# A decoder step on eight cores: head of the last stage, rows of the third gate, order of gate transfers, ScalarE table loads

### What is the reference?

```python
# end of rwkv7_branch
mean = jnp.mean(y, axis=-1, keepdims=True)
var = jnp.mean(jnp.square(y - mean), axis=-1, keepdims=True)
y = (y - mean) * lax.rsqrt(var + LNX_EPS) * lnx_w + lnx_b
y = y + jnp.sum(r * k * r_k, axis=-1, keepdims=True) * v     # the "bonus"
y = y.reshape(B, T, D_A) * g
# layer
merged = jax.nn.sigmoid(g_a) * (y_a @ w_o_a) + jax.nn.sigmoid(g_b) * (y_b @ w_o_b)
x = x + merged @ w_out
x = x + 0.5 * swiglu_ffn(x, ffn2_norm, ffn2_wg, ffn2_wu, ffn2_wd)
```

### What does the change do?

`bsel` is loaded in `mix` and kept. The scale, the bonus and the gate g are folded: `bonus` becomes (bonus + lnb) * g and g becomes g * lnw on VectorE during mixing, so that the head of `finish` multiplies by g once and adds the bonus once. The third gate gets rows of its own instead of a part of `cum`, and is computed as soon as its products are done. The small matrix comes back behind the fifth gate slice, and the two early slices are sent for after gate slice 11. The products of x with the identity that start the sums of `out` stand right behind the transposition of `merged`. For three steps one slice less is converted ahead of the step. Tables of ScalarE are loaded by hand, ahead of the waits, in all three parts (the calls in `front` and `mix` that are left out here are of the form shown).

```diff
@@ -105,6 +105,20 @@
+class Tables:
+
+    SETS = {ACT.Ln: "log", ACT.Exp: "exp", ACT.Tanh: "exp", ACT.Sigmoid: "sigmoid", ACT.Silu: "silu", ACT.Sqrt: "sqrt"}
+
+    def __init__(self, nc):
+        self.nc, self.now = nc, None
+
+    def load(self, func):
+
+        if self.SETS[func] != self.now:
+            self.nc.scalar.preload_act_table(func)
+            self.now = self.SETS[func]
+
+
@@ -1520,27 +1537,34 @@
+        table = C["tables"].load
         for kind, n in order:
...
             if kind == "root":
+                table(ACT.Ln)
                 R.wait(act, "norm")
                 nc.scalar.activation(halves(rs), R.wide("norm"), ACT.Ln, scale=1.0 / D, bias=C["eps"]).then_inc(root_logged, 1)
+                table(ACT.Exp)
                 act.wait_ge(root_logged, 1)
...
             if kind == "fss_root":
+                table(ACT.Ln)
                 act.wait_ge(kk_normed, n + 1)
                 out(("fss", n), halves(roots[:, n]), R.wide(("fss", n)), ACT.Ln, scale=1.0 / DH, bias=C["eps"])
+                table(ACT.Exp)
...
@@ -1986,6 +2020,8 @@
         sp.dma_start(self.spill_s.rearrange("h s t -> s h t"), self.gram_s[:, 0]).then_inc(self.as_out, 16)
+
+    def sp_sample_back(self, sp):
         sp.wait_ge(self.as_out, 16)
@@ -2230,9 +2266,9 @@
     for i in range(3 * FT):
-        gates += [("gate", i, 1.0)] + ([("gate_out", i // 4, 0.1)] if i in (3, 7) else [])
+        gates += [("gate", i, 1.0)] + ([("gate_out", i // 4, 0.1)] if i % 4 == 3 else [])
     middle = [step[:2] for step in weave(inverse, pages, gates) if step[0]]
-    middle += [("unpack", 0), ("gate_out", 2), ("unpack", 1)]
+    middle += [("unpack", 0), ("unpack", 1)]
@@ -2272,19 +2308,33 @@
         order = mix_order()
+        folded = sem("folded")
+
+        def fold(dve):
+
+            column = lambda n: C["pars"][:, PCOL[n]:PCOL[n] + FT, None].broadcast_to([P, FT, NAR])
+            nc.vector.tensor_tensor(B["bonus"], B["bonus"], column("lnb"), ALU.add).then_inc(folded, 1)
+            dve.wait_ge(folded, 1)
+            nc.vector.tensor_tensor(B["bonus"], B["bonus"], B["g"], ALU.mult).then_inc(folded, 1)
+            dve.wait_ge(folded, 2)
+            nc.vector.tensor_tensor(B["g"], B["g"], column("lnw"), ALU.mult).then_inc(folded, 1)
         block = ctx.enter_context(nc.Block())
...
             sp.dma_start(rw.s_sample[:], a["state"]).then_inc(rw.s_in, 16)
+            sp.dma_start(B["bsel"], a["bsel"]).then_inc(B["bsel_in"], 16)
             sp.wait_ge(fs.vn_mm, 1)
...
             rw.sp_sample_in(sp)
-            prefetch(sp, range(STREAM_AHEAD))
             for i in range(gates.SLOTS, 4 * FT):
                 gates.load(sp, i)
+                if i == gates.SLOTS:
+                    rw.sp_sample_back(sp)
+                if i == 3 * gates.SLOTS - 1:
+                    prefetch(sp, range(STREAM_AHEAD))
             rw.sp_sample_out(sp)
@@ -2366,9 +2421,9 @@
                 if step == "gate_out":
-                    if n == 2:
-                        act.wait_ge(rw.x_turned, 1)
                     gates.act(act, n)
+                    if n == FT - 1:
+                        C["tables"].load(ACT.Sqrt)
                 if step == "fp_vt":
@@ -2432,11 +2487,11 @@
-def gate_places(nc, B, place):
+def gate_places(nc, B, place, third):
...
     last = B["cum"].rearrange("p f n -> p (f n)")[0:NAR, 0:2 * 512].rearrange("p (g n) -> p g n", g=2)
-    return [first[:, 0], first[:, 1], last[:, 0], last[:, 1]]
+    return [first[:, 0], first[:, 1], third[:], last[:, 1]]
@@ -2549,15 +2604,16 @@
-    def products(self, out, i, piece, hi, lo, start, stop):
+    def products(self, out, i, piece, hi, lo, start, stop, shared=False):
         high, low = self.hi[:, i % HIGH_DEPTH, piece], self.lo[:, i % LOW_DEPTH, piece]
-        self.nc.tensor.matmul(out, hi, high, start=start, stop=False)
-        self.nc.tensor.matmul(out, hi, low, start=False, stop=False)
-        return self.nc.tensor.matmul(out, lo, high, start=False, stop=stop)
+        self.nc.tensor.matmul(out, hi, high, start=start, stop=False, skip_group_check=shared)
+        self.nc.tensor.matmul(out, hi, low, start=False, stop=False, skip_group_check=shared)
+        return self.nc.tensor.matmul(out, lo, high, start=False, stop=stop, skip_group_check=shared)
 INSIDE = {("mean", 0): -2, ("var", 0): 1, ("hn_t", 0): 2, ("hn_t", 1): 1}
+SOONER = {("o", 1): 1, ("out", 1): 1, ("hn_t", 1): 1}
@@ -2600,7 +2656,7 @@
         stream.split_buffers(ctx, place)
-        bsel, ident = sb("bsel", [P, P]), B["ident"]
+        bsel, ident = B["bsel"], B["ident"]
         y, yb, x, par, gain = B["y"], B["yb"], B["x_own"], C["par"], C["gain"]("n3")
@@ -2646,7 +2702,7 @@
             for name, n, units in steps:
-                upto = (units[-1] + 1 if units else at_of[name, n]) + LOW_DEPTH - 1
+                upto = (units[-1] + 1 if units else at_of[name, n]) + LOW_DEPTH - 1 - SOONER.get((name, n), 0)
                 while at < min(upto, stream.n):
@@ -2658,7 +2714,6 @@
         def _(sp):
-            sp.dma_start(bsel[:], a["bsel"]).then_inc(sel_in, 16)
             for i, src in loads[stream.in_mixing:]:
@@ -2678,15 +2733,13 @@
                     read(nc.vector.scalar_tensor_tensor(y, spread(psum(name, n), FT), -1.0 / DH, y, ALU.mult, ALU.add), name, n)
+                    dve.wait_ge(squared, 1)
+                    link(nc.vector.tensor_tensor(y, y, B["g"], ALU.mult))
                 if name == "var":
...
                     link(nc.vector.tensor_tensor(y, y, root[:], ALU.mult))
-                    for f in range(FT):
-                        last = nc.vector.tensor_scalar(y[:, f], y[:, f], par("lnw", f), par("lnb", f), ALU.mult, ALU.add)
-                    link(last)
                     link(nc.vector.tensor_tensor(y, y, B["bonus"], ALU.add))
-                    link(nc.vector.tensor_tensor(y, y, B["g"], ALU.mult))
                     link(nc.vector.tensor_copy(y_s[0][:], y))
@@ -2756,8 +2809,10 @@
                     if n == 1:
+                        C["tables"].load(ACT.Sqrt)
                         act.wait_ge(x_summed, 1)
                         nc.scalar.activation(rstd[:], sums[:, 2:3], ACT.Sqrt, scale=1.0 / D, bias=C["eps"][0:NAR]).then_inc(x_rooted, 1)
+                        C["tables"].load(ACT.Silu)
                 if name == "hn_t":
@@ -2795,18 +2850,19 @@
-            def chunk(out, units, hi_lo, first=None):
+            def chunk(out, units, hi_lo, first=None, begun=False):
...
                         k = 2 * j + piece
-                        mm = stream.products(out[0:NAR], i, piece, hi_lo[0][:, k], hi_lo[1][:, k], k == 0, k == 2 * len(units) - 1)
+                        mm = stream.products(out[0:NAR], i, piece, hi_lo[0][:, k], hi_lo[1][:, k], k == 0 and not begun, k == 2 * len(units) - 1, begun)
                         if first is not None:
...
-            pe.wait_ge(sel_in, 16)
+            pe.wait_ge(B["bsel_in"], 16)
+            rows = []
             for name, n, units in steps:
@@ -2815,19 +2871,20 @@
                     turn(name, n)
+                    rows.append(claim("out", n))
+                    for k in range(FT):
+                        nc.tensor.matmul(rows[n][0:NAR, k * P:k * P + P], x[:, FT * n + k], ident[:], start=k == 0, stop=False, skip_group_check=True)
                 if name == "out":
-                    dst = claim(name, n)
+                    dst = rows[n]
...
-                        if k < FT:
-                            nc.tensor.matmul(dst[0:NAR, k * P:k * P + P], x[:, FT * n + k], ident[:], start=False, stop=False)
                         if n == 1 and k == 2 * INSIDE["hn_t", 0] - 1:
...
                     was_read(pe, "merged_t", 0)
-                    chunk(dst, units, merged_s, between)
+                    chunk(dst, units, merged_s, between, True)
                 if name == "up":
@@ -2891,8 +2949,9 @@
-        B["gates"] = gate_places(nc, B, place)
-        late = (nc.sbuf_usable_end - STREAM_LATE * 4096) // 32 * 32
+        B["gates"] = gate_places(nc, B, place, top.enter_context(nc.sbuf_tensor("gate_third", [NAR, 512], F32)))
+        late = (nc.sbuf_usable_end - P * 4 - STREAM_LATE * 4096) // 32 * 32
+        B.update(bsel=nc.alloc_sbuf_tensor_at("bsel_kept", [P, P], F32, offset=late + STREAM_LATE * 4096)[:], bsel_in=kept("t_bsel_in"))
         stream = Stream(kept, nc, x_at + FT * TOK * 4, place, late, B["past"])
```

More of the change, by code:

```diff
@@ L282, in act @@
         self.nc.scalar.activation(halves(self.rs), self.ring.wide(self.t), ACT.Ln, scale=1.0 / D, bias=self.C["eps"]).then_inc(self.logged, 1)
+        self.C["tables"].load(ACT.Exp)
         act.wait_ge(self.logged, 1)
@@ L712, in _ @@
             act.dma_start(C["pars"], a["params"]).then_inc(loaded["rest"], 16)
+            C["tables"].load(ACT.Ln)
             for k in range(DK):
@@ L1555, in scalar @@
             if kind == "tanh":
+                table(ACT.Tanh)
                 act.wait_ge(lw_mixed, 1)
@@ L1558, in scalar @@
```

(13 more changed lines are left out.)

### Where does the old version spend its time?

How to read it: one execution, slowest core, us unless ns; L and a number is a source line. 1 busy time by engine, 2 the same in 40 slices (tenths; PEclk the granted TensorE clock), 3 DMA queues, 4 the chain that set the end, 5 groups by cost and what they waited for, 6 DMA issues and landing times. The chain is left out here.

```text
span 867.8 us, 15254 instructions; the slowest of 8 cores (854.3 to 867.8 us)
## 1 busy us (share of the span) xinstructions
PE 797.6 (92%) x6276; PEld 689.0 (79%) x6276; DVE 564.8 (65%) x875; ACT 409.7 (47%) x616; POOL 65.6 (8%) x65
## 2 busy tenths in 40 slices
PE   0899999999999999999999997999878985879997
PEld 0899999999999999999899995776237763546664
DVE  4979844699537996655575763345933425879896
ACT  4555432455334554453359513547143205378774
POOL 0300012100021001001000002000320030000000
PEclk9999999999999999999999996688985776799999
DMA  8233342223333324330333302003970456979990
GB/s 253 89 98 98 97 123 86 86 98 88 115 114 98 98 86 119 122 123 25 113 106 126 99 8 75 1 1 113 287 257 25 149 163 192 343 213 320 342 319 14
DMA packets 35133, 114.62 MB, mean 132 GB/s; under 512 B 6232, under 2 KB 7128, under 8 KB 35064
## 3 DMA queue, kind: packets, MB, share of 16 engines
q1 hardware_dynamic: 32328, 105.15, 38.2%
q0 software_dynamic: 2592, 8.46, 3.3%
q10 hardware_dynamic: 144, 0.04, 0.0%
HBM read 112.75 MB, written 0.87 MB: 131 GB/s over the span
## 5 line engine op out<-in xcount | busy, mean ns | idle before, releaser
L454 PE MATMUL ring_f<-f_nh,h_hi 128*128 128x260 f32 x612 | 178.1, 291 | 8.4 <-DVE f_nl L307 6.4
L455 PE MATMUL ring_f<-f_nl,h_hi 128*128 128x260 f32 x612 | 173.8, 284 | 0.0
L456 PE MATMUL ring_f<-f_nh,h_lo 128*128 128x260 f32 x612 | 173.5, 284 | 0.0
L454 PEld LDWEIGHTS ring_f<-f_nh,h_hi 128*128 128x128 f32 x612 | 116.1, 190 | 10.3 <-issue 8.5
L455 PEld LDWEIGHTS ring_f<-f_nl,h_hi 128*128 128x128 f32 x612 | 115.9, 189 | 0.6
L456 PEld LDWEIGHTS ring_f<-f_nh,h_lo 128*128 128x128 f32 x612 | 116.1, 190 | 0.0
L417 DVE TENSOR_TENSOR h_lo<-wide_raw,h_hi 128x1024 fp32r<-128x1024 f32 (+1 forms) x48 | 58.4, 1229 | 82.2 <-ACT h_hi L409 82.1
L454 PE MATMUL ring_f<-f_hh,h_hi 128*128 128x260 f32 x352 | 99.5, 283 | 0.0
L456 PE MATMUL ring_f<-f_hh,h_lo 128*128 128x260 f32 x352 | 99.4, 283 | 0.0
L455 PE MATMUL ring_f<-f_hl,h_hi 128*128 128x260 f32 x352 | 99.3, 282 | 0.0
L456 PEld LDWEIGHTS ring_f<-f_hh,h_lo 128*128 128x128 f32 x352 | 66.4, 189 | 0.0
(11 more groups left out here) (430 smaller groups left out, 1704.0 us busy)
## 6 DMA issues: line engine op xcount, KB each, us to landing
wide_raw<-in_up SPq DMA_DIRECT2D x44, 512.0 KB, 3.5
wide_raw<-in_w_in SPq DMA_DIRECT2D x27, 512.0 KB, 4.3
stream_raw<-in_up SPq DMA_DIRECT2D x21, 512.0 KB, 10.2
g_raw<-in_w_gate SPq DMA_DIRECT2D x16, 512.0 KB, 6.1
wide_raw<-in_down SPq DMA_DIRECT2D x16, 448.0 KB, 3.3
stream_raw_gated<-in_up SPq DMA_DIRECT2D x9, 512.0 KB, 10.2
wide_raw<-in_down SPq DMA_DIRECT2D x8, 512.0 KB, 3.5
stream_raw_gated<-in_down SPq DMA_DIRECT2D x7, 512.0 KB, 12.6
```

Source lines behind the costliest of these rows:

```text
L454: self.nc.tensor.matmul(out, wh, hi, start=start, stop=False, skip_group_check=shared)
L455: self.nc.tensor.matmul(out, wh, lo, start=False, stop=False, skip_group_check=shared)
L456: return self.nc.tensor.matmul(out, wl, hi, start=False, stop=stop, skip_group_check=shared)
```

### What were the times without the change?

| what | value |
|---|---|
| time, median of 3 runs | 868.22 us (865.68 to 872.72) |
| profiled execution, its own time | 869.58 us |
| its span (slowest core, core 2) | 867.8 us |
| spans of the eight cores | 854.3 to 867.8 us |
| TensorE busy | 797.6 us (92%) |
| VectorE busy | 564.8 us (65%) |
| ScalarE busy | 409.7 us (47%) |
| TensorE busy, 720 to 750 us of the span | 17.8 us of 30 |
| TensorE busy, 780 to 867 us | 83.1 us of 87 |
| granted TensorE clock, 720 to 730 us | 0.50 |
| granted TensorE clock, 730 to 750 us | 0.80 to 0.84 |
| granted TensorE clock, from 760 us on | 1.00 |

### What happened to the run time?

Faster: a run takes 0.55% less time than it did.

| what | before | after |
|---|---|---|
| median of 20 runs each, us | 869.54 | 863.69 |
| ratio after to before | | 0.9945, 95% interval 0.9926 to 0.9964 |
| profiled execution, its own time, us | 869.58 | 860.38 |
| its span (slowest core), us | 867.8 | 858.6 |
| spans of the eight cores, us | 854.3 to 867.8 | 848.5 to 858.6 |

The change makes the kernel 0.55% faster by the ratio, which is 4.8 us with an interval of 3.1 to 6.4 us; the medians of all runs differ by 5.85 us. The ratios and intervals leave out slow runs, 943.80 and 947.28 us among the twenty before and none after, in which the cores of a die are granted a lower clock wherever the clocks are on record. 13.2 us were predicted, and the time lies outside the range.

A forecast was written before the change was run, and what follows sets the result against it. It took the order of dependent steps, not the sum of TensorE's work, to bound the kernel where the change acts. Gains of about 14.5 us, less 1.5 us for late conversions, gave 855 us, range 848 to 863 us.

The forecast's parts named there:

- The mixing part: Mixing stage: TensorE's waits of 2.9 us for a gate slice and 2.8 us for the third gate shrink, 4.5 us counted.
- The table load in the head: Head of the last stage: the load between the conversions and the square root leaves the path, 1.28 us.
- The table loads elsewhere: Hand-placed loads outside the head: counted as nothing, because ScalarE has idle time around them.
- The fetch of the selection matrix: Head of the last stage: a 3.28 us fetch goes, about 2.3 us gained before VectorE's first conversion limits.
- The scale, shift and gate operations: Normalisation of y: four scale-and-shift operations go, 1.01 us, and the gate multiplication moves into a VectorE wait, about 0.5 us.
- The lookahead: Last stage: three conversions taken out, each standing once before a product's reader, 1.22 us a piece, about 3 us together.
- The clock: Products after the head's wait: about twelve issue at half clock; a shorter wait gives up to 2.3 us, half counted.
- The identity products: Products of x with the identity: they go into TensorE's waits, about 1 us.
- sixteen weight slices: Head of the last stage: slices said to be already on the core, waiting for y's normalisation; no size given.
- the 1.5 us taken off for late conversions: Deduction from the sum of about 14.5 us, for conversions that now come late: 1.5 us.

### Why the prediction came out wrong

The direction was right, the size more than double: 13.2 us were predicted, and 0.55% was measured, 4.8 us by the ratio and 5.85 us by the medians. The main cause of the gain is the head of the last stage: the last stage went from 141.4 to 136.7 us (means over the cores of one execution each). It won 3.5 us up to the end of y's normalisation and 3.4 us between the low part of merged and the second copy of x, and lost 1.4 us between that copy and hn and 0.8 us behind it. With the mixing part put back alone the last stage kept 136.8 us, so the gain does not come from there. The main causes of what is missing are that the mixing part gave about 1 us instead of 4.5, and that the table loads by hand cost 1.6 to 1.9 us net where one of them was counted as a gain of 1.28 and the others as nothing.

**The mixing part, the step that failed most.** The prediction counted 4.5 of 5.7 us of two waits, since "TensorE is almost gapless between these waits". Two things were wrong.
- The first wait, 2.9 us for a gate slice, was read from the slowest core. Two other cores had 1.6 and 1.9 us, five had next to none: 0.8 us in the mean.
- The second, 2.8 us for the third gate on every core, went away and was replaced by 2.1 to 4.0 us for a later gate slice on every core: the two early slices of 512 KB had been moved directly in front of it in the queue, with the DMA engines busy at 0.95 or more of the time from 615 us on. With those two slices moved behind the last gate slice, the wait was gone on all cores, and TensorE waited 3.1 to 4.3 us for VectorE instead of 1.46: a small inverse and two other operations stand in VectorE's order there. The mixing stretch was 123.0 us with that order against 122.4, so TensorE's wait had lain over VectorE's work.

With the mixing part put back alone the mixing stretch was 124.0 us against 122.4, inside its scatter; that the mixing edits give about 1 us is thus an estimate from means that are good to about 1 us. Over the whole mixing stretch TensorE's idle time was 11.5 us in the mean before and 11.5 us after: the waits changed their place and not their sum.

**The table load in the head**, counted with 1.28 us, is worth 0.27: with automatic loads the end of y's normalisation moves from 10.58 to 10.85 us. ScalarE was 1.28 us sooner, but the next step, the reciprocal, stands in VectorE's order behind three conversions, and these became the limit. The prediction read the chain of waits as if only the link that goes were on it.

**The table loads elsewhere**, counted as nothing, contain the one that costs: the load for Silu was put in front of a conversion that leads to hn, so that from the second copy of x to the low part of hn it takes 6.5 us instead of 5.0. In the kernel before the same load stood in front of the gate itself, off TensorE's path. TensorE's wait for hn grew from 2.9 to 4.3 us, as on core 0 of the changed kernel:

```profile
752.03 0.45 PE L2610 MATMUL e_bank<-stream_hi,e_hn_hi 128*72 128x512 f32 x1 [4.32 <-DVE e_hn_lo L2773]
```

After 2.9 us the clock stayed at full speed on four of eight cores (90.9 us from hn to the first output, 92.5 and more on the others); after 4.3 us no core was below 92.2. With all loads automatic the last stage takes 134.8 us and the kernel 861.20 us, a ratio of 0.9924 (0.9896 to 0.9952) to the kernel before. With only the Silu load moved behind the rounding of hn, the 1.4 us ahead of hn came back, but 1.0 us was lost behind it to waits for the next conversions and to the clock (136.0 us).

The Trainium skill, page "ScalarE: Activation LUTs", section "What ACT_TABLE_LOAD costs", gives a load 1283 ns and a drain of about 1380 ns more, 2.66 us for a switch. The traces agree with the first and not with the second: the load takes 1.28 us, starts 0.02 us after the operation before it and is followed by the next 0.02 us later.

**The fetch of the selection matrix**, counted with 2.3 us, is right for the slowest core and its like (about 2.4 us on four cores), and 0.9 to 1.2 us on the other four; the mean is 1.7 us.

**The scale, shift and gate operations** were counted with 1.5 us and gave 1.5: from the reciprocal's start to y's high part 4.5 us before, 3.0 after.

**The lookahead**, counted with 3 us as three times 1.22, gave 2.8: with it put back alone the second copy of x came 2.8 us later. The size is right and the reasoning was not, so that the two agree is luck: between the end of y and the low part of merged VectorE has the same seven conversions in both kernels, 12.65 us without a gap on every core, and the entry only changes their order. What it gives is one conversion less ahead of the second half of merged and of x, and part of the clock: after TensorE's wait of 2.31 us it fell on six cores of eight, after one of 1.21 us on one.

**The clock**, counted with 1.15 us, did come back and gave nothing. TensorE's wait ahead of the products with y was 4.2 to 4.7 us before, and the products behind it ran at half clock on every core, the first twelve in 4.3 to 5.2 us. In the changed kernel the wait is 1.4 to 1.8 us on seven cores, and the twelve products take 3.1 us at full clock; only on the slowest core, with a wait of 2.26 us, are they at half clock, 4.4 us. Yet the stretch from the end of y to the low part of merged is 12.65 us on all of them alike. VectorE sets it and not the products: with two of its conversions cut short it fell to 10.8 us.

**The identity products**, about 1 us: what is left of the 3.4 us between the low part of merged and the second copy of x when the lookahead's 2.8 us are taken off is 0.6 us. They were not tried alone.

The prediction also spoke of sixteen weight slices that are on the core when the last stage starts; the transfers issued ahead of it are eleven. None of its terms rests on that number.

The steps can be added up: the misses are 3.3 us (mixing), 1.0 and about 2.2 us (tables), 0.6 (fetch), 1.15 (clock) and 0.4 (identity), 8.65 us together, less the 1.5 us taken off for late conversions, which is not seen beside the 2.8 us. 13.2 less 7.15 is 6.05 us, against 4.8 to 5.85 measured. This is a balance and no proof: the mixing term is good to 1 us, the tables' term holds 0.3 us of one core's clock, and the identity term is what the others leave over.

### What carries over to other kernels?

Before a link of the chain is counted as gained, look at what the engine behind it has in its own order: here VectorE's conversions stood right behind the table load and the slow products, and they kept nearly all of what those gave up. Read a wait, and the clock behind it, on all cores before using it, since the slowest core shows its own bad luck; and when a transfer is moved in a queue that is full, ask which transfer now stands behind it. A table load written by hand is an instruction on ScalarE like any other: put it where nobody waits for what comes next, or leave it to be placed automatically.

### What did the runs show of the hardware?

TensorE's clock fell to half speed at single waits of moderate length in the last stage. At the wait ahead of the products with y, over the 64 traces of single cores from all eight kernels, it stayed at full speed in the 25 with waits of 1.16 to 1.83 us and fell in the 39 with 1.86 us and more. Elsewhere the length alone did not decide: at a wait of 1.2 us it fell on 4 of 39 cores, all four with another wait of 1.0 us shortly ahead; at 2.31 to 2.35 us on six of eight, at or just behind 2.9 us on 15 of 24, at 4.3 us on all 40. Where the products that follow were on the path, this cost 1.1 to 2.7 us. So the 1.4 us more of wait for hn cost about 2.2 us.

A slice of 512 KB that was issued behind two others, on DMA engines that were busy all the time, landed 12.9 us after its issue (core 6) where the median is 6.1 us; with the two others behind it, it landed after 6.1 to 6.3 us. The Trainium skill, page "DMA: Bandwidth & Descriptors", section "Queues, rings and completion order", says that each DMA engine takes the descriptors of a queue in the order of the ring; the run in which the two slices went behind, and the wait went away, agrees.

The same code took 66.2 to 70.6 us (means over eight cores) in a stretch of mixing that the experiments leave alone. One pair of profiled executions is no measure of a change of half a per cent; stretches without clock changes, compared on all eight cores, are.
